# VectorE's product of decay and scores in the mLSTM, moved one step further behind the argument of the exponential

**Trace summary.** The page is one execution under the profiler, slowest core; times in us unless marked ns, Lnnn a source line. Parts: engine busy times, 40 slices in busy tenths (PEclk is TensorE's granted clock), DMA queues, the critical chain, the costliest instruction groups (busy, mean ns, idle before and its releaser), DMA issues. The chain is left out here.

```text
span 3627.5 us, 43287 instructions
## 1 busy us (share of the span) xinstructions
PE 3503.7 (97%) x17634; PEld 2738.1 (75%) x17634; DVE 2143.2 (59%) x2904; ACT 1253.8 (35%) x1840; POOL 703.3 (19%) x414
## 2 busy tenths in 40 slices
PE   8999998999999999998999999989999999899999
PEld 6888743788878888744888877776888877768887
DVE  7655556765566555566765477675544565755444
ACT  3222235522243223235522245355222343542221
POOL 3342002244403432002344303200000020000000
PEclk9999999999999999999999999999999998999999
DMA  5443311444424443301444322102233321022332
GB/s 184 140 134 123 104 33 31 136 142 128 134 91 134 137 132 122 101 28 62 140 133 142 120 92 76 41 14 70 83 101 98 97 82 35 14 70 87 96 102 81
DMA packets 97957, 351.16 MB, mean 97 GB/s; under 512 B 11808, under 2 KB 12064, under 8 KB 96864
## 3 DMA queue, kind: packets, MB, share of 16 engines
q1 hardware_dynamic: 97760, 348.40, 29.8%
HBM read 345.86 MB, written 2.42 MB: 96 GB/s over the span
## 5 line engine op out<-in xcount | busy, mean ns | idle before, releaser
L417 ACT ACTIVATE w_hi<-raw 128x1024 fp32r<-128x1024 f32 (+2 forms) x538 | 556.6, 1037 | 1811.9 <-PE ps L336 1729.9
L334 PE MATMUL ps<-xs_hi,w_hi 128*128 128x512 f32 x2304 | 909.0, 395 | 2.5 <-DVE arena L1304 2.5
L336 PE MATMUL ps<-xs_hi,w_lo 128*128 128x512 f32 x2304 | 900.9, 391 | 0.0
L335 PE MATMUL ps<-xs_lo,w_hi 128*128 128x512 f32 x2304 | 900.8, 391 | 0.0
L427 DVE TENSOR_TENSOR w_lo<-raw,w_hi 128x1024 fp32r<-128x1024 f32 (+2 forms) x538 | 671.6, 1249 | 148.5 <-ACT w_hi L417 148.2
L334 PEld LDWEIGHTS ps<-xs_hi,w_hi 128*128 128x128 f32 x2304 | 435.3, 189 | 106.3 <-issue 16.3
L335 PEld LDWEIGHTS ps<-xs_lo,w_hi 128*128 128x128 f32 x2304 | 435.3, 189 | 93.5 <-issue 3.6
L336 PEld LDWEIGHTS ps<-xs_hi,w_lo 128*128 128x128 f32 x2304 | 435.2, 189 | 91.2
L334 PE MATMUL ps<-hd_hi,w_hi 128*128 128x512 f32 x1280 | 500.8, 391 | 1.2 <-DVE hd_lo L1041 1.2
L336 PE MATMUL ps<-hd_hi,w_lo 128*128 128x512 f32 x1280 | 498.8, 390 | 0.0
L335 PE MATMUL ps<-hd_lo,w_hi 128*128 128x512 f32 x1280 | 498.5, 389 | 0.0
(11 more groups left out here) (480 smaller groups left out, 4141.7 us busy)
## 6 DMA issues: line engine op xcount, KB each, us to landing
raw<-in_ffn_gu SPq DMA_DIRECT2D x264, 512.0 KB, 3.8
arena<-in_ada SPq DMA_DIRECT2D x64, 768.0 KB, 5.6
raw<-in_ffn_dn SPq DMA_DIRECT2D x96, 448.0 KB, 3.4
raw<-in_in_t SPq DMA_DIRECT2D x60, 512.0 KB, 3.7
raw<-in_ffn_dn SPq DMA_DIRECT2D x48, 512.0 KB, 3.5
raw<-in_out SPq DMA_DIRECT2D x32, 512.0 KB, 3.7
raw<-in_pleg SPq DMA_DIRECT2D x16, 512.0 KB, 3.6
raw<-in_in_r SPq DMA_DIRECT2D x8, 512.0 KB, 3.6
```

The lines of the kernel that those rows point to most:

```text
L334: T.matmul(bank, lhs_hi(k), rhs_hi(k), start=(first and k == 0), stop=False)
L335: T.matmul(bank, lhs_hi(k), rhs_lo(k), start=False, stop=False)
L336: mm = T.matmul(bank, lhs_lo(k), rhs_hi(k), start=False, stop=(last and k == kt - 1))
L417: A.activation(self.hi[:, n % HL, 0:size], raw[:, n % RAW, 0:size], ACT.Copy).then_inc(self.high_done, 1)
```

**Timings so far.**

| what | value |
|---|---|
| median of 3 runs | 3639.91 us (3623.99, 3639.91 and 3644.26) |
| the profiled execution, its own time | 3629.3 us |
| its span, first to last instruction | 3627.5 us |
| busy share of the span | PE 97%, DVE 59%, ACT 35%, POOL 19% |
| mean granted clock of TensorE | 0.986 of full speed |

**Computes.**

```
D[t,s]  = b[t] - b[s] + i[s]          for s <= t, else -inf
m[t]    = max over s of D[t,s]        (and the running state)
w[t,s]  = exp(D[t,s] - m[t])
s_[t,s] = (q[t] . k[s]) * w[t,s]
h[t]    = sum_s s_[t,s] v[s] / max(|sum_s s_[t,s]|, exp(-m[t]))
out     = (norm(h_fwd + h_bwd) * gain + skip * xc) * sigmoid(m_o)
```

**Change tried.** The product of a step goes from the iteration behind its argument to the second iteration behind it. The loop runs one iteration longer, and the waits and the buffer follow the step. No instruction is added, removed or changed in shape; only DVE's order changes, at the same places in both layers.

```diff
-                for s_ in range(len(steps) + 1):
+                for s_ in range(len(steps) + 2):
...
-                    if s_ >= 1:
-                        g, j = steps[s_ - 1]
+                    if s_ >= 2:
+                        g, j = steps[s_ - 2]
                         p, d, e = groups[g]
                         r = span(g, j)
-                        dve.wait_ge(exp_ready, s_)
+                        dve.wait_ge(exp_ready, s_ - 1)
                         dve.wait_ge(qk_copied, 8 * p + 2 * j + e + 1)
-                        wx = wgt[:, (s_ - 1) % 4, :]
+                        wx = wgt[:, (s_ - 2) % 4, :]
                         V.tensor_tensor(wx[:, r], wx[:, r], qks[:, p, e, j, r], ALU.mult).then_inc(weighted, 1)
```

**Effect.** Run time stayed within half a per cent, up by 0.29%.

The changed kernel is slower: the ratio of its time to that of the kernel before is 1.0029, 95% interval 1.0019 to 1.0039 (20 runs each), or 10.5 us of 3624.5; the medians, 3637.86 and 3624.5 us, lie 13.4 us apart. The 3639.91 us given before were the median of three runs, and these three are among the twenty that give 3624.5: the 15 us between the two are chance of the draw.

The account below looks back on a forecast made before the run. The mLSTM stages were taken as a chain of waits that ends with DVE, filled by no engine. Twice 2.0 us a layer made 4.0; 3629.3 + 4.0 = 3633.3 us, but 3640 was given, among known executions; range 3622 to 3657.

Parts of the forecast that it names:

- signs given beforehand: Marks in each stage: product 9 about 2.6 us later, product 17 2 to 4, stage 0.4 to 4.5 us longer.
- The bound: First bound of each layer: on time, with the product of step 9 now behind it; cost 1.5 us.
- The second bound: Bound 0.45 to 1.5 us later, product of step 17 an iteration of 1.48 more: 1.9 to 3.0 us, 2.0 taken.
- the 1.9 us worked out by it: Total cost in place of 4.0 us if two more DVE meetings with long POOL instructions were spared.
- let the third bound cost nothing: Third bound of each layer: existing DVE waits of 2.2 us can take up the late product; cost 0.
- the 2.0 us of the second bound: Loss per layer behind the second bound, with 1.05 us spared, taken as the whole layer's loss.
- The ring: Four buffers: an argument waits until PE has read four steps back; claimed short by 0.8 us an iteration without a reciprocal.
- Waits removed, counted 0: DVE's waits before products, after each layer's first three: 4.8 us could go, 0 counted as gain.
- the 11.1 us counted as kept: Waits before products of steps 5, 7, 9 and 17, both layers: exponentials come no earlier, so 11.1 us stay.
- the third rival: Clearly slower: buffer waits in both layers cost 12.8 us, giving 3642.1 us; chance 0.2.

Follow-up runs that it names:

- e3: The changed kernel with bound and reciprocals one iteration later: stages 132.0 us together, ratio 1.0013 (0.9992 to 1.0033).
- e8: The kernel before once more, unaltered, for a second profile: stages 129.1 us together, ratio 0.9993 (0.9982 to 1.0003).
- e9: The changed kernel with unread matmuls in PE's pauses ahead of steps 9, 17 and 24: stages 132.5 us together, ratio 0.9990 (0.9975 to 1.0004).
- e10: The kernel before with three unread matmuls on PE ahead of step 24 only: stages 128.6 us together, ratio 0.9988 (0.9972 to 1.0005).
- e4: The changed kernel with six weight buffers in place of four: stages 136.0 us together, ratio 1.0023 (1.0014 to 1.0032).
- e2: The kernel before with only the bound moved, ahead of its iteration's product: stages 135.9 us together, ratio 1.0043 (1.0029 to 1.0056).

**Why the prediction was right or wrong.**

Right: slower, by an amount within 0.5%, at a time (3637.86) inside the range. Too small: the forecast of 4.0 us against 10.5 (6.9 to 14.1 by the interval). That the forecast median, 3640, came within 2.2 us of 3637.86 is luck: the four executions that it was built on lay high, with a mean of 3634.4 against the twenty runs' median of 3624.5, and this made up for the cost that was missing. Of the signs given beforehand two failed in layer 1: the product of step 17 came 4.9 us later and not 2 to 4, the stage grew by 6.8 us and not by 4.5 at most.

- **The bound.** As predicted: bound at its old time, product of step 9 behind it, 2.4 us later (2.6 predicted); products 10 to 13 later by 1.2 to 1.5 us in layer 0 and 1.4 to 2.5 in layer 1 (1.5 predicted). e3 shows that this place decides: with these products ahead of the bounds again, nothing is lost.
- **The second bound.** The wait of 1.05 us under POOL's long instruction wasn't spared. The product of step 16 met it again, POOL's row first:

```profile
595.41 1.34 POOL L2090 TENSOR_TENSOR arena<-arena 128x512 f32<-128x512 f32 x1
```

```profile
595.54 1.75 DVE L2058 TENSOR_TENSOR arena<-arena 128x512 f32<-128x512 f32 x1
```

  The bound came 0.8 and 2.2 us later in the two layers (0.45 to 1.5 predicted), the product of step 17 3.7 and 4.9. The rule that the prediction took from the Trainium skill, SBUF — State Buffer, section Who interferes with whom, held again, 1.75 us behind a POOL instruction that began first; the guess that the meeting would change didn't, and the 1.9 us worked out by it are void.
- **The third bound, "let the third bound cost nothing".** It held. The product of step 24 is the last ahead of this bound in the changed order; from its start to the last addition a layer takes 17.9 and 19.8 us after, 21.2 and 20.4 before (20.5 and 21.6 in e8). The wait of 1.5 us before the product of step 28 is gone in layer 0 and 0.25 us in layer 1.
- **From the second bound to the third: the step that failed.** The sum carried the 2.0 us of the second bound to the end unchanged, as if PE and the ring went on as before. But from the product of step 18 to that of step 24 each layer of the kernel before takes 6.97 us, in both of its profiles (6.96 once), and the changed kernel 10.3 and 10.6, in both of its own: 3.3 to 3.6 us a layer that had no term. The windows between these two products, in both layers, before and then after:

```profile
598.12:605.09 6.97, 4.83 (x17) 2.63 (x16) 6.77 (x17) 5.03 (x15) 2.59 (x6) 1.00 0.00 1
1671.72:1678.69 6.97, 4.83 (x17) 2.63 (x16) 6.77 (x18) 5.03 (x15) 2.60 (x6) 1.00 0.00 0
```

```profile
602.35:612.66 10.31, 8.86 (x22) 4.89 (x20) 6.88 (x17) 5.99 (x17) 3.96 (x7) 0.67 0.00 0
1679.98:1690.59 10.61, 9.75 (x22) 5.77 (x21) 6.81 (x16) 5.96 (x17) 3.97 (x7) 0.56 0.00 0
```

  The granted clock fell from 1.00 to 0.67 and 0.56, and the arguments waited for buffers that PE had not read yet. With PE's pauses filled (e9), the same order and the same four buffers, this stretch takes 7.2 us in both layers.
- **The clock, which had no term.** With PE filled in both orders the stages differ by 4.4 us from step 2 on (110.5 in e9, 106.1 in e10), near the forecast's 4.0; without filling by 9.0 to 10.3. So about 5 to 6 us of the loss go with the half clock. That 4.4 is so near 4.0 is luck in part, since the 1.05 us of the second bound were not spared, and e9 and e10 fill at different places. The earlier trace rows held a hint, 0.92 and 0.97 in a program at 0.986, though a part of the 0.92 is the slow start. The Trainium skill, TensorE: Matmul & The Clock Gate, section HAM oscillation — how this bites in real kernels, describes bursts of matmuls that each begin slow after a wait for a DMA; the trace agrees for a wait on POOL's mask, with 1.06 us behind a pause of 2.67 against 0.59 in e9.
- **The ring.** The prediction named more than 6 us of buffer waits a layer as the mark of the third rival. They came, 8.6 and 9.6, and the rival's 12.8 us are near the measured 10.5; yet e3 has 14.7 us of them at 132.0, e9 13.9 at 132.5, and e4 none at 136.0. The mark was badly chosen: such a wait says where the idle time lies.
- **Waits removed, counted 0.** Right in effect: 15.4 us of them went, and no time was gained. The reading behind it was wrong: of the 11.1 us counted as kept (products of steps 5, 7, 9 and 17) 0.7 us are left. Their exponentials didn't come earlier, as predicted, but DVE came to these products later, with the product before still to do, and waited for no more than 0.33 us (step 5).

**What to carry to other kernels.**

Where a loop hands each step on through several engines, look at what a moved instruction now stands behind: one product behind a wait that has nothing to do with it cost 4.2 to 4.8 us in the stages (e2), and the 15.4 us of waits that the change removed gave nothing back. Judge by the time at which the consumer starts, not by the sum of the waits, which moved from one line to another here. Read the granted clock of a stretch with pauses before pricing a longer pause; a pause can be paid twice.

**What the runs showed of the hardware.**

Matmuls that nobody needs, in pauses of 2 to 3 us, made the changed kernel faster: ratio 1.0029 (1.0019 to 1.0039) and 1.0053 (1.0040 to 1.0065) without them, 0.9990 (0.9975 to 1.0004) with. A pause alone doesn't settle what follows: behind one of 1.17 us the 512 columns of step 20 took 1.10 us in layer 0 of the kernel before and 1.77 us in layer 1 of e10. And the program's rest, behind the second mLSTM stage, has two lengths, 1924 to 1929 and 1940 to 1945 us, with stretches at half clock in the longer one; what chooses between them stays open.
